# Expert-choice experts: the second half's hidden tile turned in two pieces of two column blocks

### What is the reference?

```python
def expert_choice_moe(x, w_router, w_gate_up, w_down):
    B, S, _ = x.shape
    cap = CAPACITY_FACTOR * S // N_EXPERTS_2          # 2 * 1024 // 16 = 128
    aff = jax.nn.softmax((x @ w_router).astype(jnp.float32), axis=-1)
    gates, idx = lax.top_k(jnp.swapaxes(aff, 1, 2), cap)
    bi = jnp.arange(B)[:, None, None]
    xs = x[bi, idx]
    g, u = jnp.split(jnp.einsum('becd,edf->becf', xs, w_gate_up), 2, axis=-1)
    out = jnp.einsum('becf,efd->becd', jax.nn.silu(g) * u, w_down) * gates[..., None].astype(x.dtype)
    return jnp.zeros_like(x).at[bi, idx].add(out)
```

### What was edited?

The turn takes a range of column blocks in place of a half. For the second half of `hid` it is called twice, for blocks 4 and 5 and for blocks 6 and 7, with 16 transposes of 32x64 in each call; a new semaphore `hT_third` tells of the first piece and `hT_last` of the second. TensorE waits for `hT_third` ahead of block 4 and for `hT_last` ahead of block 6. The first half of `hid` and both halves of `xT` keep 16 transposes of 32x128.

```diff
                         if k == 0:
                             E.hold(hT_first, now(e))
-                        if k == KD // 2:
+                        if k == 4:
+                            E.hold(hT_third, now(e))
+                        if k == 6:
                             E.hold(hT_last, now(e))
...
-                V.open(hT_first, hT_last, x_ready, x_taken, y_ready)
+                V.open(hT_first, hT_third, hT_last, x_ready, x_taken, y_ready)
...
-                def turn(dst, src, half):
-                    blocks = src[:, half * HALF:(half + 1) * HALF].rearrange("p (k q c) -> p k q c", q=4, c=32)
+                def turn(dst, src, ks):
+                    blocks = src[:, ks[0] * P:ks[1] * P].rearrange("p (k q c) -> p k q c", q=4, c=32)
                     for g in range(4):
                         for q in range(4):
-                            m = nc.vector.transpose(dst[32 * q:32 * q + 32, 4 * half:4 * half + 4, 32 * g:32 * g + 32], blocks[32 * g:32 * g + 32, :, q, :])
+                            m = nc.vector.transpose(dst[32 * q:32 * q + 32, ks[0]:ks[1], 32 * g:32 * g + 32], blocks[32 * g:32 * g + 32, :, q, :])
                     return m
...
-                    turn(hidT, hid, half).then_inc(hT_last if half else hT_first, 1)
+                    if half:
+                        for ks, ready in (((4, 6), hT_third), ((6, 8), hT_last)):
+                            turn(hidT, hid, ks).then_inc(ready, 1)
+                    else:
+                        turn(hidT, hid, (0, 4)).then_inc(hT_first, 1)
```

More of the change, by code:

```diff
@@ L3077, in choice_phase @@
         py = ph.ps("py", [P, D])
-        names = "ic_ready x_first x_late x_taken x_ready g_used half_psum silu hid_ready hT_first hT_last d_used y_ready sent added warmed".split()
-        (ic_ready, x_first, x_late, x_taken, x_ready, g_used, half_psum, silu, hid_ready, hT_first, hT_last, d_used, y_ready, sent,
+        names = "ic_ready x_first x_late x_taken x_ready g_used half_psum silu hid_ready hT_first hT_third hT_last d_used y_ready sent added warmed".split()
+        (ic_ready, x_first, x_late, x_taken, x_ready, g_used, half_psum, silu, hid_ready, hT_first, hT_third, hT_last, d_used, y_ready, sent,
          added, warmed) = [ph.sem(n) for n in names]
@@ L3283, in turn_x @@
                         V.hold(g_used, now(e, KD))
-                        turn(xT, xg, half).then_inc(x_ready, 1)
+                        turn(xT, xg, (4, KD)).then_inc(x_ready, 1)
                         V.hold(x_ready, now(e + 1))
@@ L3289, in turn_x @@
                         V.hold(g_used, now(e, KD, KD // 2))
-                        turn(xT, xg, half)
+                        turn(xT, xg, (0, 4))
                 def gated(e, half):
```

### Where does the old version spend its time?

How to read it: one execution, slowest core, us unless ns; L and a number is a source line. 1 busy time by engine, 2 the same in 40 slices (tenths; PEclk the granted TensorE clock), 3 DMA queues, 4 the chain that set the end, 5 groups by cost and what they waited for, 6 DMA issues and landing times. The chain is left out here.

```text
span 4361.4 us, 65818 instructions
## 1 busy us (share of the span) xinstructions
PE 4170.4 (96%) x24680; PEld 2288.7 (52%) x24681; DVE 2092.9 (48%) x4759; ACT 1071.6 (25%) x1831; POOL 277.3 (6%) x326
## 2 busy tenths in 40 slices
PE   9999999998999999989999899999899997999997
PEld 6555446776444688854555444444444454444443
DVE  4564464444422421233665545555556446455455
ACT  2364223444210011111554000000346331000002
POOL 0000002222000010110000000000000000000000
PEclk9999999999999899999999899999999998999999
DMA  2301155332332399951115588888411144898886
GB/s 88 152 27 31 30 215 150 90 90 64 121 119 73 135 389 368 369 214 39 40 56 201 195 316 345 311 338 325 167 39 34 58 159 183 311 350 314 320 341 241
DMA packets 411749, 807.86 MB, mean 185 GB/s; under 512 B 140944, under 2 KB 276112, under 8 KB 378640
## 3 DMA queue, kind: packets, MB, share of 16 engines
q1 hardware_dynamic: 382496, 704.01, 43.9%
q0 software_dynamic: 16848, 61.35, 4.9%
q10 hardware_dynamic: 12192, 39.46, 2.3%
HBM read 682.77 MB, written 121.63 MB: 184 GB/s over the span
## 5 line engine op out<-in xcount | busy, mean ns | idle before, releaser
L3167 PE MATMUL ec0e_pg<-ec_wg,ec0e_xT 128*128 128x512 f32 x1024 | 442.1, 592 | 1.5 <-ACT ec0e_xT L3234 1.5
L3167 PE MATMUL ec1e_pg<-ec_wg,ec1e_xT 128*128 128x512 f32 x1024 | 442.1, 592 | 1.5 <-ACT ec1e_xT L3234 1.5
L3167 PEld LDWEIGHTS ec0e_pg<-ec_wg,ec0e_xT 128*128 128x128 f32 x1024 | 194.5, 190 | 246.3 <-issue 246.3
L3167 PEld LDWEIGHTS ec1e_pg<-ec_wg,ec1e_xT 128*128 128x128 f32 x1024 | 194.5, 190 | 246.1 <-issue 246.1
L3186 PE MATMUL ec0e_py<-late_wd,ec0e_hidT 128*128 128x512 f32 x512 | 227.8, 598 | 8.4 <-DVE ec0e_hidT L3278 8.4
L3186 PE MATMUL ec1e_py<-late_wd,ec1e_hidT 128*128 128x512 f32 x512 | 226.2, 595 | 7.8 <-DVE ec1e_hidT L3278 7.8
L3516 PE MATMUL lrui_pA<-lrui_xT,lrui_w 128*128 128x512 f32 x512 | 221.3, 592 | 1.4 <-DVE lrui_xT L3669 1.4
L785 PE MATMUL front_pz<-h_h_all,h_w 128*128 128x512 f32 x480 | 209.5, 594 | 3.2 <-PEq L91 3.2
L3186 PEld LDWEIGHTS ec0e_py<-late_wd,ec0e_hidT 128*128 128x128 f32 x512 | 96.5, 191 | 137.2 <-issue 137.2
L3186 PEld LDWEIGHTS ec1e_py<-late_wd,ec1e_hidT 128*128 128x128 f32 x512 | 95.9, 190 | 135.7 <-issue 135.7
L3278 DVE STREAM_TRANSPOSE ec0e_hidT<-ec0e_hid 32x128 f32<-32x128 f32 x512 | 155.0, 303 | 15.6 <-DVE ec0e_hid L3295 5.1
(11 more groups left out here) (682 smaller groups left out, 6787.6 us busy)
## 6 DMA issues: line engine op xcount, KB each, us to landing
ec_wg<-in_moe_w_gate_up_dram SPq DMA_DIRECT2D x256, 1024.0 KB, 8.2
late_wd<-in_moe_w_down_dram SPq DMA_DIRECT2D x256, 512.0 KB, 8.8
moe_wb<-in_w_dram SPq DMA_DIRECT2D x32, 1024.0 KB, 13.4
h_h_all<-in_w_dram SPq DMA_DIRECT2D x32, 1024.0 KB, 13.0
yb<-mlaa_zero SPq DMA_DIRECT2D x1, 16384.0 KB, 43.1
moe_w2b<-in_w_dram SPq DMA_DIRECT2D x16, 1024.0 KB, 12.5
mixed_mixT<-in_w_dram SPq DMA_DIRECT2D x16, 1024.0 KB, 12.4
yb<-ahead_rows ACTq DMA_DIRECT2D x32, 512.0 KB, 7.0
```

The costliest lines, as they stand in the source:

```text
L3167: return nc.tensor.matmul(pg[:, b, :], xT[:, k, :], wg[:, k, b * HALF:(b + 1) * HALF], start=k == 0, stop=k == KD - 1)
```

### How long did it take before?

| what | value |
|---|---|
| median of 3 runs | 4370.56 us (4369.21 to 4375.03) |
| the profiled execution's own time | 4363.58 us |
| its span, first to last instruction | 4361.4 us |
| mean granted TensorE clock | 0.983 of full speed |
| PE matmul busy | 4170.4 us, 96% |
| DVE busy | 2092.9 us, 48% |
| ec0e down projection, L3186: busy; idle before it, released by `hidT` | 227.8 us; 8.4 us |
| ec1e down projection, L3186: busy; idle before it, released by `hidT` | 226.2 us; 7.8 us |
| `hidT` turns, L3278, in each phase | 512 instructions, 155.0 us |
| `xT` turns, L3278, in each phase | 480 instructions, 145.2 us |

### Faster or slower?

Run time went up by 1.7%.

The changed kernel took 4444.62 us (median of 4 runs, 4440.65 to 4448.73), the kernel before 4370.02 beside it: a ratio of 1.017, with a 95% interval from 1.0156 to 1.0185, 75 us slower. The profiled execution took 4444.05 us, with a span of 4441.9.

The account below looks back on a forecast made before the run. TensorE was taken to set the pace in the two expert-choice phases, with VectorE nearly as long between experts. Each expert ending 1.02 us later, over 15 handovers in each phase, adds 31 us: 4401 us, range 4381 to 4415.

Parts of the forecast that it names:

- the price of a short turn: VectorE's turns of hid's second half: 235 ns for 64 columns, 7.94 us for both pieces, 2.89 us more than before.
- the wait in the down projection: TensorE's wait for the second half's turned tile, midway through the down projection: 0.39 us an expert, removed by the change.
- under 4.6 us a piece: Condition for removing the down projection's wait: a piece of the turns takes under about 4.6 us; 3.97 us was forecast.
- released 0.15 us later: Next expert's tokens, turned 2.89 us later and released 0.15 us after that, arrive at 3753.15; before, used at 3752.13.
- waits longer: TensorE gains 0.39 us, then waits for the next tokens: each expert ends 1.02 us later, 31 us in all.
- The way to the other side: VectorE's short turn costs at most 0.20 us, tokens come in time, 12 us saved, 4359 us; faster given 0.11.

### Why was the prediction right on the cause and wrong on the size?

The kernel became slower by 75 us where 31 us were forecast (4401 us, with a range up to 4415). The main cause is the one that was foreseen: the second half's tile, turned by 32 instructions of 32x64 in place of 16 of 32x128, keeps VectorE busy for 8.00 us instead of 5.05, and so the next expert's tokens, turned behind it on the same engine, come too late. With 8 of the 16 turns of those tokens left out, and the short turns kept, the kernel took 4359.75 us, 10 us less than before the change. With the two signals kept and the long turns put back it took 4370.91 against 4369.92 us, so the extra semaphore and wait are not the cause.

**Right: the price of a short turn.** It was estimated as 235 ns, from the slope of another VectorE operation, and measured as 236. The 32 were to take 7.94 us and took 8.00. Halving the columns took off only 67 of 303 ns: on a line through the two sizes 303 - 2 x 67 = 169 ns stay with every instruction, however short. The Trainium skill (VectorE: DVE Perf Modes, "The TRN2 errata") says that VectorE's operations on operands in SBUF, the on-chip memory, pay a fixed extra latency per instruction, so that many small tiles pay it many times; the 236 against 303 ns agree.

**Right: the wait in the down projection goes.** It was put at 0.39 us an expert. The condition was stated too loosely, as under 4.6 us a piece: by the forecast's own figures that holds for the first piece, while both together had to be done in 8.13 us (24 of the 32 matmuls, 10.41 us at 6.94 us for 16, stand ahead of the second piece, and the turns start 2.13 us behind the first of them and need 0.15 us to release it). The 8.00 us just kept it. In the changed kernel the 32 matmuls run without a break, and where the tokens came in time the period fell from 41.73 to 41.24 us, a gain of 0.49.

**Wrong by 0.55 us an expert: "released 0.15 us later".** The prediction let the next expert's first matmul follow 0.15 us behind the turned tokens. It took this from a wait that stands right ahead of its matmul, that for the turned hidden tile. The wait for the tokens stood ahead of two more, for the multiply and for the first weights. As long as the tokens were early, TensorE had all three behind it in good time; once they were late, the steps for the other two came after them, and the first matmul came 0.70 us behind the tokens. With the wait for the tokens moved behind the other two it came 0.15 us behind them. The handover into the last expert, which is outside the loop and compares its semaphores with constants, shows only 0.06 us in the changed kernel (the tokens end at 4372.79, the matmul starts at 4372.85). At 28 handovers inside the loop this is 28 x 0.55 = 15 us.

**Wrong by about 24 us: that TensorE "waits longer" and no more.** The sum priced a pause at its length. In the changed kernel a pause of 1.96 us was followed in 14 of 28 experts by a stage that began at a low clock (0.52 to 0.57 of full speed over the first 3.45 us in five of them), and each of these 14 stages took 29.40 instead of 27.70 us: 14 x 1.70 = 24 us. With six idle 128x128 matmuls put behind each down projection of the loops all stages took 27.70 us and the kernel 4415.46, 29 us less. With the wait moved, which shortened the pause to 1.41 us and took the 0.55 us away as well, it took 4409.46 us: 40 us above the kernel before, with an interval from 32 to 46, so still a little more than the 31 forecast. Of the 40, its periods of 42.89 in place of 41.73 us make 30 x 1.16 = 35; where the other 5 lie is not shown.

The forecast 31, the 15 of the release and the 24 of the clock make 70 of the 75 us. Of the rest, 4 us are 0.14 us a handover inside the loops: 0.06 of longer turns, and 0.08 because a stage that starts after a pause takes 27.54 us to its end and not 27.46.

**The way to the other side** was that a turn's cost would go with its columns, with at most 0.20 us for a short one; it measured 0.236. That bound was a little too wide as well: at 0.20 us, with the 13 ns between turns, the 32 take 6.82 us, and the tokens come at 3750.11 + 1.77 + 0.15 = 3752.03, 0.29 us after TensorE would want them at 3751.74. The time given for tokens that come in time, 4359 us, is close to the 4359.75 that the kernel took when half of those turns were left out, in part by luck: 30 periods shorter by 0.49 us in that trace would save 15 us, and the kernel became 10 faster.

What stays open: why the clock fell after 14 of the 28 equal pauses, mostly every second one, and not after the others, and from what length on a pause brings it, since none of the shorter ones, 1.31 to 1.50 us ahead of such a stage, was followed by it.

### What carries over to other kernels?

Cutting one signal into two by cutting the instructions in two is paid on the engine that does them, and the bill comes at whatever stands next in its queue: here the tokens turned next had 3752.13 - 3750.11 = 2.02 us to spare before the change, and the price was 2.95. Ahead of such a split, look up what the same engine must deliver next, and by when. And a pause that comes up on TensorE is to be priced with what follows it, the waits that stand behind the late one and the clock, and not by its length; of several waits put the one that is likely to be late last.

### What did the runs show of the hardware?

A TensorE pause as short as 1.96 us, once in each 43 to 45 us of otherwise unbroken matmuls, was followed in 14 of 28 cases by a stage that lost 1.70 us at its start, with a granted clock of 0.52 to 0.57 over the first 3.45 us in five of them (mostly 1.2 GHz). None of 30 pauses of 1.41 us was followed by one, and none of 28 pauses of some 2 us that were filled with 1.5 us of idle matmuls. The Trainium skill (TensorE: Matmul & The Clock Gate, Part 1) has half and full speed as the two states of TensorE's clock, and a third only once three cores of a die run dense matmuls. The 0.55 and 1.00 of these stretches, on one core, fit a mix of the two and full speed.

Two waits of a loop, whose values are worked out from the loop's counter, cost TensorE 0.55 us when they stand between a late signal and the first matmul (0.70 us from the tokens' end to the matmul, and 0.15 with the late wait put last). They are free while the signal is early: before the change the first matmul followed the down projection without a pause. In this kernel each such wait is followed by an increment of a semaphore of the engine's own, which a wait against a constant has not; how the 0.55 us divide between the two is not shown.
